# Encoder layer on eight cores: the first RMS norm computed on the transposed input, chunk by chunk

### What is the reference?

```python
def rmsnorm(x, gain):
    return x * lax.rsqrt(jnp.mean(x * x, axis=-1, keepdims=True) + EPS) * gain

h = rmsnorm(x, norm_gain)                      # x: tokens x 1024
q, k, v, ag, pu, pg, ma, mp = jnp.split(h @ w_in, pts, axis=-1)
q = rmsnorm(q.reshape(B, N, 16, 64), q_gain)   # per head
k = rmsnorm(k.reshape(B, N, 4, 64), k_gain)
a = (sink_attention(q, k, v, bias, sinks) * silu(ag)) @ w_attn_br
p = (pool_branch(pu) * silu(pg)) @ w_pool_br
y = x + (sigmoid(ma) * a + sigmoid(mp) * p) @ w_out
```

### Which lines change?

The first stage reads `xT`, the input with channels on partitions, which the kernel already read for the residual. A chunk is squared by ScalarE in f32; the mean over channels is an f32 matmul with a matrix of 1/1024, which leaves the mean in every partition. For the first chunk eight such matmuls accumulate; for the others GpSimd first adds the eight blocks of squares (`tree`) and one matmul follows. Ln and Exp of 416 columns give the inverse root, and VectorE writes `hT` with one multiply per channel block (`ht`). Transposes, identity, gain broadcast and row statistics go. The per-head means of k and q units are made in pairs: two matmuls into banks 5 and 6, one Ln and one Exp over both. Values move behind k and q of each chunk, so k leads the ring. At the start one weight block is loaded, and the others after three quarters of the first chunk.

```diff
+SQUARES = ((1, 0, 0, 0), (1, 1, 0, 1), (2, 0, 1, 0), (2, 1, 1, 1), (3, 0, 1, 5), (3, 1, 2, 0), (4, 0, 2, 4), (4, 1, 2, 5))
+MEANS = ((0, 4), (1, 3), (2, 2), (3, 1))
+NORMS = {(0, 4): range(0, 3), (0, 5): range(3, 8), (1, 4): range(0, 4), (1, 5): range(4, 8),
...
     def unit(typ, i, c):
         step("qa", typ, i, c, banks=[bk.rot(0, 5)], blocks=[(typ, i, 0)])
-        flush()
         waiting.append((typ, i, c))
+        if len(waiting) == 3:
+            step("qb", waiting.pop(0), waiting.pop(0))
...
     for c in range(NCH):
         for n, (typ, i) in enumerate([("k", 0), ("k", 1), ("q", 0), ("q", 1), ("q", 2), ("q", 3)]):
             unit(typ, i, c)
-            for t in nxt[n:n + 1]:
-                step("xa", t)
-            for t in old[n:n + 1]:
-                values(t)
-            if n >= 2:
-                for t in nxt[n - 2:n - 1]:
-                    xb(t)
+            for cs, p, cw, nw in SQUARES:
+                if (cw, nw) == (c, n):
+                    step("sq", cs, p)
+                    if p == 1:
+                        step("tree", cs)
+            if (c, n) in MEANS:
+                mean(c + 1)
+            n0 = (3, 2, 2, 2, 1)[c]
+            if 0 <= n - n0 < len(TILES[c]):
+                values(TILES[c][n - n0])
+            if (c, n) in NORMS:
+                norms(c + 1, NORMS[c, n])
...
# SyncE
-            for t in range(4):
-                x_load(e, t)
+            for p in range(4):
+                e.dma_start(out=xbuf[:, 0, 2 * p:2 * p + 2, :].rearrange("p k c -> p (k c)"), in_=xT[p // 2, :, (p % 2) * 2 * CH:(p % 2 + 1) * 2 * CH]).then_inc(x0_in[p], 16)
...
# GpSimd
-            for i in range(4):
-                load(i)
-
-            e.wait_ge(x_in[3], 16)
-            for i in range(4, RING):
+            load(0)
+
+            e.wait_ge(x0_in[2], 16)
+            for i in range(1, RING):
                 load(i)
...
+                if kind == "tree":
+                    c, = a
+                    n = 4 * (c - 1)
+                    e.wait_ge(xsq_done, 4 + 2 * (c - 1) + 1)
+                    e.tensor_tensor(out=sqf[:, 0:2, :], in0=sqf[:, 0:2, :], in1=sqf[:, 2:4, :], op=ALU.add).then_inc(tree, 1)
+                    e.wait_ge(xsq_done, 4 + 2 * (c - 1) + 2)
+                    e.tensor_tensor(out=sqf[:, 4:6, :], in0=sqf[:, 4:6, :], in1=sqf[:, 6:8, :], op=ALU.add).then_inc(tree, 1)
+                    e.wait_ge(tree, n + 2)
+                    e.tensor_tensor(out=sqf[:, 0:2, :], in0=sqf[:, 0:2, :], in1=sqf[:, 4:6, :], op=ALU.add).then_inc(tree, 1)
+                    e.wait_ge(tree, n + 3)
+                    e.tensor_tensor(out=sqf[:, 0, :], in0=sqf[:, 0, :], in1=sqf[:, 1, :], op=ALU.add).then_inc(tree, 1)
...
# ScalarE
+                if kind == "sq":
+                    c, p = a
+                    if c == 0:
+                        ks = slice(2 * p, 2 * p + 2)
+                        e.wait_ge(x0_in[p], 16)
+                    else:
+                        ks = slice(4 * p, 4 * p + 4)
+
+                        e.wait_ge(*full(("ms", c - 1)))
+                        e.wait_ge(x_in[2 * (c % 2) + p], 16 * ((c + 1) // 2))
+                    e.activation(out=sqf[:, ks, :], in_=xbuf[:, c % 2, ks, :], func=AF.Square).then_inc(xsq_done, 1)
+                elif kind == "ms":
+                    c, = a
+                    b, u = banks[0]
+                    e.wait_ge(filled[b], u)
+                    if c >= 2:
+                        e.wait_ge(h_done, 8 * (c - 1))
+                    e.activation(out=rsx[:, c % 2, :], in_=pb[b][:, 0:CH], func=AF.Ln, bias=EPS).then_inc(emptied[b], 1)
+                    e.wait_ge(emptied[b], u)
+                    e.activation(out=rsx[:, c % 2, :], in_=rsx[:, c % 2, :], func=AF.Exp, scale=-0.5).then_inc(rx_done, 1)
...
                 elif kind == "qb":
-                    b, u = banks[0]
-                    i = units.index(a) + 1
-                    e.wait_ge(filled[b], u)
-                    if i > 4:
-                        e.wait_ge(*gone(("qa",) + units[i - 5]))
-                    e.activation(out=rst[:, i % 4, :], in_=pb[b][:, 0:CH], func=AF.Ln, bias=EPS).then_inc(emptied[b], 1)
-                    e.wait_ge(emptied[b], u)
-                    e.activation(out=rst[:, i % 4, :], in_=rst[:, i % 4, :], func=AF.Exp, scale=-0.5).then_inc(rs_done, 1)
+                    n = units.index(a[0]) // 2 + 1
+                    e.wait_ge(mean_full, n)
...
+                    e.activation(out=rst[:, n % 2, :, :], in_=pb56[:, :, 0:CH], func=AF.Ln, bias=EPS).then_inc(mean_gone, 1)
+                    e.wait_ge(mean_gone, n)
+                    e.activation(out=rst[:, n % 2, :, :], in_=rst[:, n % 2, :, :], func=AF.Exp, scale=-0.5).then_inc(rs_done, 1)
...
# VectorE
+                if kind == "ht":
+                    c, k = a
+                    if c == 0 and k == 0:
+                        e.wait_ge(par_in, 16)
+                    e.wait_ge(rx_done, c + 1)
+                    e.scalar_tensor_tensor(out=hT[:, k, cols(c)], in0=xbuf[:, c % 2, k, :], scalar=gain8[:, k:k + 1], in1=rsx[:, c % 2, :], op0=ALU.mult, op1=ALU.mult).then_inc(h_done, 1)
...
# TensorE
+                if kind == "ms":
+                    c, = a
+                    b, u = banks[0]
+                    if u > 1:
+                        e.wait_ge(emptied[b], u - 1)
+                    if c == 0:
+                        e.wait_ge(ones_done, 2)
+                        for k in range(8):
+                            e.wait_ge(xsq_done, k // 2 + 1)
+                            ins = e.matmul(pb[b][:, 0:CH], lhsT=ones_f, rhs=sqf[:, k, :], start=(k == 0), stop=(k == 7))
+                    else:
+                        e.wait_ge(tree, 4 * c)
+                        ins = e.matmul(pb[b][:, 0:CH], lhsT=ones_f, rhs=sqf[:, 0, :], start=True, stop=True)
+                    ins.then_inc(filled[b], 1)
...
                 elif kind == "qb":
...
+                    n = units.index(a[0]) // 2 + 1
...
+                    e.wait_ge(sq_done, 2 * n)
+                    for w in range(2):
+                        ins = e.matmul(pb[5 + w][:, 0:CH], lhsT=bd_bf[:, :], rhs=sqr[:, (2 * n - 1 + w) % 4, :], start=True, stop=True)
+                    ins.then_inc(mean_full, 1)
```

More of the change, by code:

```diff
@@ L21 @@
 RING = 8
-XS = 8
 GORDER = (3, 2, 1, 0)
@@ L28 @@
 EARLY_TILES = (EARLY * CH + 127) // 128
-NEW_TILES = [[t for t in range(NT + 1) if (c * CH + 127) // 128 <= t < (c * CH + CH + 127) // 128] for c in range(NCH)]
+TILES = [[t for t in range(NT + 1) if c * CH < min(t * 128 + 128, NTOK) <= c * CH + CH] for c in range(NCH)]
 STORED = [(typ, i) for typ, n in (("k", 2), ("v", 2), ("q", 8), ("ag", 8), ("pu", 8), ("pg", 8), ("ma", 8), ("mp", 8),
@@ L34 @@
 NBLK = len(STORED)
+SQUARES = ((1, 0, 0, 0), (1, 1, 0, 1), (2, 0, 1, 0), (2, 1, 1, 1), (3, 0, 1, 5), (3, 1, 2, 0), (4, 0, 2, 4), (4, 1, 2, 5))
+MEANS = ((0, 4), (1, 3), (2, 2), (3, 1))
+NORMS = {(0, 4): range(0, 3), (0, 5): range(3, 8), (1, 4): range(0, 4), (1, 5): range(4, 8),
+         (2, 3): range(0, 3), (2, 4): range(3, 6), (2, 5): range(6, 8),
+         (3, 2): range(0, 2), (3, 3): range(2, 4), (3, 4): range(4, 6), (3, 5): range(6, 8)}
 def cols(c):
@@ L70, in plan, with mean, norms @@
     waiting = []
-    nt = [0]
     def unit(typ, i, c):
         step("qa", typ, i, c, banks=[bk.rot(0, 5)], blocks=[(typ, i, 0)])
-        flush()
         waiting.append((typ, i, c))
[L78 to L87, removed]
+        if len(waiting) == 3:
+            step("qb", waiting.pop(0), waiting.pop(0))
     def values(t):
         for sq in range(1 if t < NT else 2):
[L91 to L97, removed]
-        xb(t)
-        if t < 3:
-            values(t)
+            step("v", t, sq, banks=[bk.use(7)], blocks=[("v", 0, 0), ("v", 1, 0)])
+    def mean(c):
+        step("ms", c, banks=[bk.use(7)])
+    def norms(c, ks):
+        for k in ks:
+            step("ht", c, k)
+    for p in range(4):
+        step("sq", 0, p)
+    mean(0)
+    norms(0, range(8))
     for c in range(NCH):
-        nxt = NEW_TILES[c + 1] if c + 1 < NCH else []
-        old = NEW_TILES[c][3:] if c == 0 else NEW_TILES[c]
         for n, (typ, i) in enumerate([("k", 0), ("k", 1), ("q", 0), ("q", 1), ("q", 2), ("q", 3)]):
             unit(typ, i, c)
-            for t in nxt[n:n + 1]:
-                step("xa", t)
-            for t in old[n:n + 1]:
-                values(t)
-            if n >= 2:
-                for t in nxt[n - 2:n - 1]:
-                    xb(t)
-        if c == 0:
-            step("setup", banks=[bk.use(5)])
+            for cs, p, cw, nw in SQUARES:
[10 more added lines that the diff above has]
+                norms(c + 1, NORMS[c, n])
+        if c == 1:
+            step("setup", banks=[bk.use(7)])
     step("toeplitz")
@@ L289, in build_program @@
     cG = din("cG", [32, 384])
-    cM = din("cM", [128, 256])
+    cM = din("cM", [128, 128])
     yT = dout("yT", [10, 128, 4 * CH])
@@ L314, in build_program @@
```

(125 more changed lines are left out.)

22 lines of the change are left out of this document (8 added, 14 removed).

### Where does the old version spend its time?

How to read it: one execution, slowest core, us unless ns; L and a number is a source line. 1 busy time by engine, 2 the same in 40 slices (tenths; PEclk the granted TensorE clock), 3 DMA queues, 4 the chain that set the end, 5 groups by cost and what they waited for, 6 DMA issues and landing times.

```text
span 741.3 us, 12247 instructions; the slowest of 8 cores (730.9 to 741.3 us)
## 1 busy us (share of the span) xinstructions
PE 666.0 (90%) x3868; PEld 349.8 (47%) x3868; DVE 296.9 (40%) x466; ACT 337.9 (46%) x596; POOL 171.3 (23%) x233
## 2 busy tenths in 40 slices
PE   4778787999999999986777999999986999999998
PEld 2444444555555555542322444444443555555554
DVE  2465543330003355445778344544642211221243
ACT  4376744883333333356776775767531111111100
POOL 3000001000007867230010123222310332233310
PEclk9999978999999999998999999999998999999999
DMA  8968847112120213130012343544587455443373
GB/s 202 243 185 100 118 113 118 30 29 43 30 43 15 41 18 58 15 57 1 1 22 75 58 72 57 73 73 71 87 191 206 97 122 136 105 104 57 58 184 149
DMA packets 36270, 64.08 MB, mean 86 GB/s; under 512 B 3665, under 2 KB 18193, under 8 KB 36210
## 3 DMA queue, kind: packets, MB, share of 16 engines
q0 software_dynamic: 17552, 31.27, 27.6%
q1 hardware_dynamic: 18656, 32.05, 16.1%
q10 hardware_dynamic: 2, 0.00, 0.0%
HBM read 82.39 MB, written 12.64 MB: 128 GB/s over the span
## 4 chain that ended last, share of the span: by engine, by line
PE 66%; ACT 10%; issue 8%; DMA 7%; POOL 4%; DVE 4%; ACTq 0%; SPq 0%; DVEq 0%; POOLq 0%
PE psum L965 56%; DMA ring<-wts 3%; ACT ga L699 2%; PE psum L1044 2%; ACT arena L729 2%; PE psum L1070 2%; PE psum L1074 2%; PE psum L1021 2%; ACT ga L674 2%; DMA yT<-xrx 1%; ACT ga L701 1%; PE psum L1060 1%; DMA yT<-pw_sb 1%; POOL arena L634 1%; POOL arena L638 1%
## 5 line engine op out<-in xcount | busy, mean ns | idle before, releaser
L965 PE MATMUL psum<-hT,ring 128*128 128x416 bf16 x2000 | 382.3, 346 | 13.4 <-DVE hT L810 5.0
L965 PEld LDWEIGHTS psum<-hT,ring 128*128 128x128 bf16 x2000 | 195.0, 99 | 178.8 <-issue 35.8
L585 POOL DMA_DIRECT2D ring<-wts x116 | 63.3, 548 | 321.1 <-PE psum L965 308.4
L729 ACT ACTIVATE arena<-psum 128x1024 bf16<-128x1024 f32 (+1 forms) x70 | 65.2, 932 | 27.9 <-PE psum L1044 25.6
L788 ACT ACTIVATE arena<-psum 128x416 bf16<-128x416 f32 x48 | 24.8, 517 | 111.7 <-PE psum L965 111.6
L933 DVE SCALAR_TENSOR_TENSOR arena<-arena,psum 128x416 f32<-128x416 bf16 x48 | 28.2, 588 | 105.1 <-PE psum L965 105.1
L863 DVE TENSOR_TENSOR arena<-arena 128x1024 bf16<-128x1024 bf16 (+1 forms) x70 | 46.3, 666 | 53.3 <-ACT arena L729 38.9
L965 PE MATMUL psum<-ga,ring 128*128 128x416 bf16 x320 | 64.3, 345 | 0.0
L965 PE MATMUL psum<-gp,ring 128*128 128x416 bf16 x320 | 63.0, 340 | 0.0
L965 PE MATMUL psum<-qm,ring 128*128 128x416 bf16 x320 | 58.1, 339 | 4.3 <-DVE xrx L947 1.9
L891 DVE TENSOR_TENSOR arena<-arena 128x860 f32<-128x860 f32 (+1 forms) x20 | 21.4, 1072 | 74.0 <-ACT arena L753 67.4
(11 more groups left out here) (84 smaller groups left out, 632.8 us busy)
## 6 DMA issues: line engine op xcount, KB each, us to landing
ring<-wts POOLq DMA_DIRECT2D x116, 256.0 KB, 4.7
gp<-x SPq DMA_DIRECT2D x16, 512.0 KB, 14.1
yT<-arena SPq DMA_DIRECT2D x28, 208.0 KB, 1.9
arena<-xT SPq DMA_DIRECT2D x6, 832.0 KB, 4.3
scr<-ga SPq DMA_DIRECT2D x1, 3072.0 KB, 33.6
arena<-scr SPq DMA_DIRECT2D x4, 512.0 KB, 7.8
pw_sb<-xT SPq DMA_DIRECT2D x6, 208.0 KB, 4.5
xrx<-xT SPq DMA_DIRECT2D x6, 208.0 KB, 4.4
```

Source lines behind the costliest of these rows:

```text
L585: e.dma_start(out=ring[:, i % RING, :], in_=wts[STORED.index((typ, j))]).then_inc(w_in[i % RING], 16)
L729: e.activation(out=praw[0:nk, n % 2, :, 0:4 * nq], in_=pb01[0:nk, :, 0:4 * nq], func=AF.Exp, scale=0.125).then_inc(sc_gone, 1)
L965: ins = e.matmul(pb[b][:, 0:CH], lhsT=wb[:, kc, :], rhs=src[:, kc, cols(c)], start=(kc == 0), stop=(kc == 7))
```

### How long did it take before?

| | |
|---|---|
| time, median of 3 | 742.08 us (740.98 to 792.31) |
| profiled execution | 742.84 us, span of its slowest core 741.3 us |
| TensorE matmul busy | 666.0 us (90%) |
| ScalarE busy | 337.9 us (46%) |
| VectorE busy | 296.9 us (40%) |
| GpSimd busy | 171.3 us (23%) |
| granted TensorE clock, cores | 0.972 to 0.991 |

### Faster or slower?

The kernel now needs 3.6% more time.

The changed kernel took 770.59 us (median of 4 runs) against 743.86 us before: ratio 1.0365, 95% interval 1.0319 to 1.0411. It is slower by 27 us; 722 us had been forecast. One run of each kernel was in the chip's slower state (844.5 and 792.3 us), and the ratio is that of the other three of each, 769.2 to 771.3 against 741.0 to 745.6 us. The profiled execution spans 768.2 us on its slowest core, the granted TensorE clock of the cores is 0.951 to 0.955, and TensorE's matmuls are busy 677.0 us, 11 us more than before although it has less to do: at the lower clock a unit of eight matmuls counts 2.98 us instead of 1.57.

The account below looks back on a forecast made before the run. The first stage, where TensorE has breaks, was to shorten by 4 (head) + 10 (middle) + 6 (end of stage) = 20 us; what follows is bound by TensorE, so all reaches the end: 722 us, range 710 to 735 us.

Parts of the forecast that it names:

- I expect 16 us per chunk, so 10 us less: First stage, middle chunks: TensorE work per chunk falls to about 14 us, so chunks take 16 us instead of 18.
- The list of what changes for ScalarE: First stage: ScalarE loses 17 statistics of about 1.6 us and half the fixed part of 100 Ln and Exp.
- GpSimd's instructions were priced right: First stage: four sums of squares added on GpSimd, about 7.5 us each, at 1.06 us per 416 elements.
- half of the fixed part of 100 Ln and Exp: First stage, ScalarE: this fixed cost is saved, counted within the 10 us gain of the middle chunks.
- The strongest way to be slower: First stage: TensorE waits before each mean, 6 us in four chunks; clock falls, start gains nothing; about 758 us.
- Slower by over 2%: Whole kernel: the outcome class of a time more than 2% above the kernel before, chance 0.04.
- net 4 us: Start of first stage: first k projection ends at 23 instead of 29.5 us, three value tiles move behind it.
- The end of the stage: Behind the last chunk: q4 loads earlier, the 4.26 us weight wait and part of the slow clock go, 6 us.
- head and middle: First stage: 4 us gained up to the first k projection and 10 us over the chunks after it.

### Why was the prediction wrong?

**The main cause of the outcome.** The changed kernel took 770.6 us against 743.9, and two parts of the change cost it, each about as much as the other. Together they cost more than the 27 us, since the rest of the change gains:

- The sums of squares on GpSimd. With them moved to eight bf16 matmuls on TensorE the kernel took 754.0 us, 16.6 us less. They cost in two ways. TensorE, in order, stood 4.09 and 4.35 us before two chunk means until GpSimd was done. And a norm on VectorE beside a GpSimd add stretched from 0.64 us to as much as 2.3 us; five in a row took 8.74 us instead of 3. With a load like it on GpSimd and nobody waiting for it the kernel took 763.1 us, and with no such load (the mean then taken from one block of eight) 757.1 us: about 6 us for the collision and 7.5 us for the waiting, each within some 4 us.
- Paired per-head means, and one PSUM bank for all values and chunk means. With means one by one and two banks the kernel took 749.8 us, 20.8 us less; with means one by one and the one bank 760.1 us. So 10.5 us came back with the pairs and 10.2 us more with the second bank, which the values had before and lost to the pairs. A finished value tile kept its bank for 2.8 us more (in chunk 3), because its copy stood on VectorE behind the two multiplies of a pair, which waited for the pair's Ln and Exp (0.86 and 0.90 us); the next value tile stood for that bank, 8.8 us in four waits. Three value tiles waited 2.7 us in all for the Ln of a chunk mean in the same bank.

With both undone the kernel took 732.1 us. The two gains add up (37.4 us apart, 38.5 us together), and the kernel is then 11.7 us faster than before: they are the whole loss. They are not the whole distance to the 722 us forecast, of which 10 us are still missing.

**The step that failed: "I expect 16 us per chunk, so 10 us less".** It was derived from busy time. The profile before shows TensorE busy 15 to 17 of 20 us in this stage, and I took the work removed from each engine as time won. The work did shrink, if by less than said: 136 transposes went and ScalarE's busy time fell from 337.9 to 326.4 us. The list of what changes for ScalarE had left out the new squares, 16.2 us. But a chunk was paced by chains of waits between engines none of which was busy all the time (from 80 to 120 us TensorE 25 us, VectorE 18, ScalarE 16, GpSimd 13), and the change made the chains longer: squares, four GpSimd instructions, matmul, Ln, Exp, eight norms in front of the first k. From the first k projection to the last q3 the stage took 26 us per chunk ((147.9 - 17.8) / 5), where it had been (120.3 - 28.0) / 5 = 18.5. That is 7.5 us more per chunk instead of 2 us less. GpSimd's instructions were priced right (1.95 us for 832 elements, against 2.1), and as busy time on an engine without other work they looked free. The share of the span says nothing on that: GpSimd, busy for 23% of the span before and 26% after, came to stand on the path.

**The pairs were put down as a gain.** The saving, "half of the fixed part of 100 Ln and Exp", is real: 0.86 us for a Ln of two against 0.51 each. Behind the five chunks it bought nothing, since TensorE takes 1.58 us per q unit there with pairs or without; in the five chunks it delayed the results on which VectorE's queue stands. That VectorE's in-order queue ties the value copy to the norm of q was not in the prediction at all, not even as a rival.

**The collision was not in it either.** The norm reads two operands from SBUF, `xbuf` and the inverse root. "SBUF — State Buffer" of the Trainium skill says, under "Who interferes with whom", that such an instruction contends with a GpSimd instruction that reads SBUF, and it calls the contention for the ports that the two engines share an exclusive lock. The traces agree: the norm of 0.64 us takes up to 2.3 us beside a GpSimd add, never over 0.652 us in the runs without one. With one of the two large operands in PSUM no stretching is seen: at 54.41 us two such multiplies took 1.21 us beside a GpSimd add, the same 1.21 as without.

**The strongest way to be slower came true in part.** It was that TensorE stands before each mean for the sum and the slow f32 matmul, 6 us in each of four chunks, that the clock falls with it and the head gains nothing: 758 us. "Slower by over 2%" had a chance of 0.04. TensorE stood 4.1 to 4.4 us in two of four chunks. The clock did fall behind the stops: 0.69 from 60 to 80 us and 0.74 from 100 to 120 us, in which a unit of 1.57 us takes 2.98. What was missing to 770 us is the collision, the pairs and the bank. A loss of 6 us per chunk that is named in the sum's own terms deserved more than 0.04.

**The head: "net 4 us" was 0 to 1.** The first k projection ended at 22 us as forecast (23), 7 us earlier than before. But I counted only the input's arrival. The other weights are issued at 10 us and share the DMA engines with the second chunk's input, busy 1.08 of the time from 20 to 30 us; one load took 20.3 us to land, and TensorE waited 0.96 and 3.14 us for them and came back at the lower clock. The first k of chunk 1 ended at about 46 us in both kernels on the slowest core, about 1 us earlier in the median of the cores. No run changed the order of the loads, so that the late weights cost the gain is read from the waits and not shown by undoing them.

**The end of the stage: right in kind.** With k at the head of the ring the wait of 4.26 us for q4's weights is gone. Of the 6 us forecast, 3.4 were there on the slowest core: the last q3 ends 27.6 us later than before, the first gate starts 24.2 us later. In front of it the last value tile waited 3.20 us for its bank, until that was undone.

**What was right underneath.** With sums, pairs and bank out of the way the kernel took 732.1 us against 743.8, 11.7 us less (the interval allows 7 to 16 us). I forecast 20: over half of it was there, under a loss three times as large. But it did not come where I put it. In the median of the cores the last q3 of the five chunks was done at 118.7 us before and at 113.4 us then, 5 us earlier where head and middle should have given 14; the first gate started at 160.1 and 150.1 us, so the end of the stage gave another 5 us of its 6. From one chunk's first k to the next's it then took 23.2, 19.8, 18.4 and 17.6 us: even without the two causes no chunk came down to 16 us. What holds the chunks above 16 us then, and what each of the changes that are left is worth, stays open.

Left open: how the 16.6 us split exactly between waiting and collision (each run's interval is some 3 us wide either way), how much of the 20.8 us would come back with two banks and the pairs kept, and how much of each part is the stop itself and how much the lower clock behind it. No run held the clock fixed.

### What carries over to other kernels?

Before work moves to an idle engine, write down the chain that it joins and what each in-order queue has ahead of it: a wait of 4 us costs TensorE 4 us, and the lower clock after it more. Batching saves fixed cost and adds latency; do it only where nobody stands behind the result, and give a second bank to whatever passes through a queue that can wait. Before GpSimd is given elementwise work, look for VectorE instructions on the path that read two large operands from SBUF.

### What did the runs show of the hardware?

- A VectorE instruction held up by GpSimd shows no idle time in the profile: the wait is inside its duration (0.64 us became up to 2.3 us). The sign is a mean above the median, 832 against 644 ns.
- GpSimd is held up less: its adds of 832 elements took 1.95 us alone and 2.10 to 2.38 us beside the norms.
- Two f32 instructions make the chunk mean of 416 columns: 0.94 us at the full clock, 1.59 us at the lower. Eight bf16 matmuls of the same width took 1.57 us at the full clock. The kernel with these eight (754.0 us) was not slower than the one with the single f32 matmul and no sum at all (757.1 us).
